# A decoder trunk's prefix pass: the next chunk's projection written between the stages of the current chunk's recurrence

## The chip, the cores and the metric

The kernel runs on the 8 cores of one Trainium2 chip. The batch has 4 sequences of 4096 tokens; each core takes one half of one sequence (2048 tokens). Every core runs the same program and none talks to another. The time is that of the slowest core, in device microseconds, and a run of the kernel before is compared with runs of the kernel after on the same chip.

## The reference, cut to what matters

The model is one layer: a mixer (a gated linear recurrence of 4 heads beside a causal pooling), cross-attention into 256 memory tokens, and a squared-ReLU MLP of width 4096, each behind an RMSNorm, with residual adds. The part that matters here is the recurrence:

```python
h = rmsnorm(x, norm_mix_g[l])
z = jnp.einsum('bsd,de->bse', h, w_in[l])
q_pre, f_pre, i_pre, g_pre, p = jnp.split(z, split_at, axis=-1)
f = lb + (1.0 - lb) * jax.nn.sigmoid(f_pre)
log_f = jnp.log(f)
k = 1.0 - f
# S_t = diag(f_t) S_(t-1) + k_t v_t^T, with v = i_pre;  o_t = S_t^T q_t
state = exp(b_last) * state + einsum('bhsk,bhsv->bhkv', k * exp(b_last - b), v)   # b = cumsum(log_f)
```

The state S is 128 x 128 for each head. A core that has the second half of a sequence needs the state at the end of the first half. It gets it by going over those 2048 tokens itself, computing only k, v and the state, no outputs. This is the **prefix pass**. Cores with the first half go over zeros, since the program is the same for all.

## The kernel before

The program is written as a list of operations for each engine (PE, ACT, DVE, POOL, and SP for loads of x). A small scheduler (`Sched`, lines 68 to 188) records which operation last wrote and last read each buffer and puts semaphore waits ahead of an operation where they are needed. It doesn't reorder: **each engine runs its operations in the order in which the Python code records them**, and an operation that waits holds up everything behind it on its engine. ACT also needs a table load when it goes from Sigmoid to Ln or Exp, or back; Ln and Exp share a table, and copies and squares need none of their own.

The prefix pass (lines 717 to 766) has four chunks of 512 tokens, q = 0 to 3. The layout of one chunk is this:

- **norm_elem** (469): on ACT four squares with a sum (line 460) over blocks of 128 x 1024, then Ln and Exp of the statistics (463, 465); on DVE four products (472) into the buffers `hb`.
- **norm_T** (476): 32 transposes on PE (483) through four PSUM banks, evacuated in turn by ACT (449) and DVE (451) into `hT[q % 2]`.
- **Projection**: four groups "f" of 8 matmuls with N = 512 (proj_B, line 519), each followed by a Sigmoid on ACT (741) and a tensor_scalar on DVE (743) that give k of one head in `kq_k[h]`; then four groups "v" (proj_A, line 528), evacuated by ACT and DVE in turn into `vtok`.
- **Recurrence**, heads 0 and 1 first, then heads 2 and 3, each as a list of seven stages (`pf_front_stages`, 647): Ln of 1 - k (546, ACT); a scan over the 512 tokens (654, DVE); extract of the last column (660, DVE); a small Exp (664, ACT); subtract (669, DVE); a big Exp (580, ACT); product k * exp (595, DVE). Then `pf_pe` (681): transposes (611, PE), their evacuation (449, ACT), and four accumulated matmuls against `vtok` for each head (688, PE). `pf_step` (693) adds the product into the state (698, DVE). Heads 0 and 2 share one set of scratch buffers (`tC`, `tD`, `kd`, `kdT`), heads 1 and 3 the other.

The order before, for each chunk: norm_elem of the next chunk (recorded ahead of this chunk's projection, so that ACT and DVE do it while PE multiplies), loads of x, the projection, norm_T of the next chunk, and then the recurrence of this chunk with nothing beside it. Loads of x go through SP's queue; weights through POOL's queue. At the start the weight loads after the second wait for the first blocks of x, and loads of x for the third and fourth chunk wait for those weight loads to be over, since both are recorded against the buffers of x.

After the prefix come the keys and values of the memory tokens (768 to 792, with a load of two tiles `memst` that lie in the same bytes as `vtok` and the gate buffers), and then two supertiles of mixer, attention and MLP, which take the rest of the time.

## Time and profile before

| | before |
|---|---|
| median of 2 runs | 1374.3 us (1373.93 to 1374.67) |
| the profiled execution | 1373.48 us; span of its slowest core 1371.6 us |
| span of the cores | 1364.6 to 1371.6 us; granted clock 0.858 to 0.867 |
| busy, share of the span | PE 75%, DVE 40%, ACT 36%, PE's weight loads 35%, POOL 23% |
| prefix pass | 0 to 188.1 us: PE busy 91.0, ACT 86.6, DVE 83.1, granted clock 0.78 |
| the rest | 1183.5 us: PE busy 943.5, granted clock 0.87 |

The profile is one execution, read on its slowest core. Busy time is summed over instructions; PE's matmuls overlap in part. The granted clock is the share of full speed (2.4 GHz) that TensorE got; 0.5 is 1.2 GHz. A timeline row gives the start, the length, the engine, the line of the kernel, the operation, how many there were, and in brackets how long the engine had been idle and what it waited for. "SPq" is SP's queue issuing a transfer.

### The profile page before, as it was taken

The page shows a single profiled execution, that of the slowest core. Times are in us where ns is not written, and L with a number is a line of the kernel's source. Part 1 is how long each engine was busy: PE and PEld are TensorE (multiplying, and loading weights), DVE is VectorE, ACT ScalarE, POOL GpSimd, SP SyncE. Part 2 cuts the span into 40 slices and gives each one's busy share as a digit, 9 for nine tenths or more (in the row PEclk, how much of TensorE's full clock was granted, in tenths as well). Part 3 has the DMA queues.
Part 4 walks back from the last instruction along what each step waited for, and adds up shares of the span by engine and source line. Part 5 has one row for each costly group of instructions (what it writes and reads, how often), then busy time and mean ns, then how long its engine had stood idle before and what let it go on. Part 6 is the DMA issues. An engine that isn't in the chain of part 4 may idle for free.

```text
span 1371.6 us, 16701 instructions; the slowest of 8 cores (1364.6 to 1371.6 us)
## 1 busy us (share of the span) xinstructions
PE 1034.5 (75%) x5136; PEld 481.8 (35%) x5136; DVE 544.7 (40%) x863; ACT 495.1 (36%) x949; POOL 309.2 (23%) x320
## 2 busy tenths in 40 slices
PE   1556636937938889999999495487488899999996
PEld 0223323413413334444444242233233344444442
DVE  1545442574575444122122354726843442121133
ACT  2545433562563443111112334724724431111132
POOL 2000001610611003222232341115200032222231
PEclk9777758957957999999999797588589999999998
DMA  9961018000009444082644493000192440735202
GB/s 216 156 198 62 0 47 123 16 1 1 1 1 149 82 62 62 0 124 33 91 63 70 130 186 90 1 0 1 25 161 46 62 62 9 114 48 75 31 31 92
DMA packets 70293, 93.44 MB, mean 68 GB/s; under 512 B 3008, under 2 KB 62528, under 8 KB 70208
## 3 DMA queue, kind: packets, MB, share of 16 engines
q0 software_dynamic: 60992, 61.08, 30.9%
q1 hardware_dynamic: 9216, 31.31, 7.0%
q8 instruction: 43, 0.70, 0.2%
q14 instruction: 42, 0.34, 0.1%
HBM read 145.07 MB, written 8.39 MB: 112 GB/s over the span
## 4 chain that ended last, share of the span: by engine, by line
PE 54%; DVE 12%; ACT 12%; issue 9%; DMA 8%; POOL 4%; SPq 1%; DVEq 1%; ACTq 0%; POOLq 0%
PE bank L528 28%; PE bank L519 21%; DMA sb_wslots<-w_xv 3%; POOL scr L1049 2%; ACT scr L449 2%; DMA sb_xres<-xp 2%; DVE scr L451 2%; DMA sb_xres<-x 1%; ACT scr L460 1%; DVE scr L1021 1%; DMA y<-sb_xres 1%; POOL scr L591 1%; DVE scr L849 1%; DVE scr L472 1%; PE bank L483 1%
## 5 line engine op out<-in xcount | busy, mean ns | idle before, releaser
L528 PE MATMUL bank<-sb_wslots,scr 128*128 128x512 bf16 x1824 | 427.1, 397 | 71.0 <-POOL scr L1049 39.0
L519 PE MATMUL bank<-scr,sb_wslots 128*128 128x512 bf16 (+1 forms) x1952 | 435.4, 384 | 12.0 <-DVE scr L855 7.0
L536 DVE TENSOR_TENSOR sb_xres<-sb_xres,bank 128x512 f32<-128x512 f32 x192 | 131.9, 687 | 446.1 <-PE bank L528 446.1
L528 PEld LDWEIGHTS bank<-sb_wslots,scr 128*128 128x128 bf16 x1824 | 183.6, 102 | 312.9 <-issue 120.0
L519 PEld LDWEIGHTS bank<-scr,sb_wslots 128*128 128x128 bf16 x1952 | 192.0, 100 | 247.9 <-issue 32.0
L1049 POOL TENSOR_TENSOR scr<-scr 128x512 bf16<-128x512 f32 x128 | 144.8, 1131 | 261.4 <-ACT scr L1047 257.8
L1047 ACT ACTIVATE scr<-bank 128x512 f32<-128x512 f32 x128 | 76.2, 597 | 338.1 <-PE bank L519 313.1
L460 ACT ACTIVATE scr<-sb_xres 128x1024 bf16<-128x1024 f32 x80 | 84.6, 1057 | 177.5 <-DVE sb_xres L536 147.9
L472 DVE SCALAR_TENSOR_TENSOR scr<-sb_xres,sb_stat,sb_gain 128x1024 bf16<-128x1024 f32 x64 | 89.3, 1456 | 108.9 <-ACT sb_stat L465 108.9
L483 PE MATMUL bank<-sb_ident,scr 128*128 128x128 bf16 x528 | 41.7, 242 | 77.6 <-DVE scr L472 66.1
L106 POOL DMA_DIRECT2D sb_wslots<-w_ff x32 | 28.5, 890 | 278.4 <-PE bank L528 162.3
L449 ACT COPY scr<-bank 128x512 bf16<-128x512 bf16 (+1 forms) x100 | 57.4, 577 | 72.3 <-PE bank L483 29.2
L611 PE MATMUL bank<-sb_ident,scr 128*128 128x128 bf16 x128 | 18.4, 300 | 73.1 <-DVE scr L595 60.1
L483 PEld LDWEIGHTS bank<-sb_ident,scr 128*128 128x128 bf16 x528 | 37.1, 110 | 84.6 <-issue 81.6
L591 POOL TENSOR_TENSOR scr<-scr,sb_hvec 128x512 bf16<-128x512 bf16 x16 | 18.1, 1131 | 154.6 <-DVE scr L587 149.2
L106 POOL DMA_DIRECT2D sb_wslots<-w_in x10 | 8.8, 885 | 186.6 <-PE bank L779 174.4
L451 DVE COPY scr<-bank 128x512 bf16<-128x512 bf16 (+1 forms) x68 | 28.3, 416 | 54.6 <-ACT scr L449 54.6
L643 ACT ACTIVATE sb_smid<-sb_Sst,sb_hvec 128x128 bf16<-128x128 f32 x128 | 40.5, 391 | 19.3 <-DVE sb_Sst L633 19.1
L820 POOL TENSOR_TENSOR scr<-scr 128x527 f32<-128x527 f32 (+3 forms) x40 | 46.2, 1156 | 3.5 <-POOL scr L820 0.2
L910 PE MATMUL bank<-scr,sb_smid 128*128 128x64 bf16 x128 | 26.7, 211 | 26.8 <-ACT sb_smid L643 20.0
L633 DVE SCALAR_TENSOR_TENSOR sb_Sst<-sb_Sst,sb_hvec,bank 128x128 f32<-128x128 f32 x128 | 37.6, 344 | 8.9 <-PE bank L622 6.3
L611 PEld LDWEIGHTS bank<-sb_ident,scr 128*128 128x128 bf16 x128 | 11.1, 126 | 80.0 <-issue 79.5
(107 smaller groups left out, 755.6 us busy)
## 6 DMA issues: line engine op xcount, KB each, us to landing
sb_wslots<-w_ff POOLq DMA_DIRECT2D x32, 1024.0 KB, 12.9
sb_wslots<-w_in POOLq DMA_DIRECT2D x10, 1024.0 KB, 14.4
sb_xres<-xp SPq DMA_DIRECT2D x16, 512.0 KB, 10.6
sb_xres<-x SPq DMA_DIRECT2D x16, 512.0 KB, 6.2
y<-sb_xres SPq DMA_DIRECT2D x16, 512.0 KB, 3.1
sb_gain<-gains SPq DMA_DIRECT2D x9, 512.0 KB, 7.9
sb_wslots<-w_out POOLq DMA_DIRECT2D x4, 1024.0 KB, 16.5
sb_wslots<-w_xq POOLq DMA_DIRECT2D x4, 1024.0 KB, 14.1
```

Source lines behind the costliest of these rows:

```text
L449: S.op("act", lambda e: e.copy(dst_ap, src_ap), reads=reads, writes=writes)
L451: S.op("dve", lambda e: e.tensor_copy(dst_ap, src_ap), reads=reads, writes=writes)
L460: S.op("act", lambda e, xap=xap, i=i: e.activation(out=hb[i].ap, in_=xap, func=AF.Square, accum_out=st_ap[:, i:i + 1]), reads=[xb], writes ...
L472: S.op("dve", lambda e, xap=xap, i=i: e.scalar_tensor_tensor(hb[i].ap, xap, rs(i), gain_t[gslot][:], ALU.mult, ALU.mult), reads=[xb, stb, ...
L483: S.op("pe", lambda e, bk=bk, kk=kk, i=i, kc=kc: e.transpose(bk.bf[:, kk * 512 + i * 128: kk * 512 + (i + 1) * 128], hb[i].ap[:, kc * 128: ...
L519: S.op("pe", lambda e, bk=bk, kc=kc: e.matmul(bk.f[:, 0:ncols], unit_ap[:, kc, 128 * mchunk:128 * mchunk + 128], hT_src.ap[:, kc, col0:col ...
L528: S.op("pe", lambda e, bk=bk, j=j: e.matmul(bk.f[:, :], lhs_view.ap[:, j, 128 * blk:128 * blk + 128], unit_ap[:, j, :], start=(j == 0), st ...
L536: S.op("dve", lambda e: e.tensor_tensor(xa, xa, bk.f[:, :], ALU.add), reads=[xbuf[blk]], writes=[xbuf[blk], bk.buf])
L643: S.op("act", lambda e: e.activation(out=smid[:, h, j, :], in_=Sst[:, cur, h, :], func=AF.Copy, scale=c.hv[:, 16 + ch:17 + ch]), reads=[S_ ...
L820: S.op("pool", lambda e, dst=dst, cur=cur, sh=sh, lo=lo: e.tensor_tensor(dst.ap[:, lo:528], cur[:, lo:528], cur[:, lo - sh:528 - sh], ALU. ...
L1047: S.op("act", lambda e, bk=bk, rt=rt: e.activation(out=rt.ap, in_=bk.f[:, :], func=AF.Relu), writes=[bk.buf, rt])
L1049: S.op("pool", lambda e, rt=rt, fc=fc, u=u: e.tensor_tensor(u.ap[:, fc, :], rt.ap, rt.ap, ALU.mult), reads=[rt], writes=[u])
```

## The change

The prefix chunks are arranged anew. The start is now: norm_elem(0), norm_T(0), projection(0), then norm_elem(1), norm_T(1). Then for each chunk q two lists are made. The first is the recurrence of chunk q as 18 steps: seven stages of heads 0 and 1, their `pf_pe`, seven stages of heads 2 and 3, `pf_step` of heads 0 and 1, `pf_pe` and `pf_step` of heads 2 and 3. The second is the projection of chunk q + 1 in eight steps (f0 to f3, v0 to v3; a ninth for the halo at chunk 3), then norm_elem(q + 2) and norm_T(q + 2) as one step each, where there are such chunks. `pweave` records one step of the first list and one of the second in turn, until both are used up. Since two chunks are in work at once, k and v have two sets: odd chunks use `kq_q` in place of `kq_k`, and `vtok2`, which is made of the four gate buffers. Both are otherwise used only after the prefix. The operations themselves, their number and their shapes stay the same.

```diff
--- before.py
+++ after.py
@@ -326,7 +326,9 @@
         junk = hb[3]
         PH = ar.cur
         vtok = ar.alloc(4096, BF16, "p (n c) -> p n c", n=4)
-        gate = [ar.alloc(1024, BF16) for _ in range(4)]
+        _gate_blk = ar.alloc(4096, BF16)
+        gate = [View(_gate_blk.ap[:, 512 * h_:512 * h_ + 512], _gate_blk.bufs[h_:h_ + 1]) for h_ in range(4)]
+        vtok2 = View(_gate_blk.ap.rearrange("p (n c) -> p n c", n=4), _gate_blk.bufs)
         mixedT = ar.alloc(8192, BF16, "p (k t) -> p k t", k=8)
         pbuf = [ar.alloc(4 * 528, F32) for g in range(4)]
         kq_k = [ar.alloc(2048, F32) for _ in range(4)]
@@ -543,8 +545,8 @@
             pass
 
         def hg_ln(c):
-            S.op("act", lambda e: e.activation(out=c.Cv, in_=kq_k[c.h].ap, func=AF.Ln, scale=-1.0, bias=1.0),
-                 reads=[kq_k[c.h]], writes=[c.tC])
+            S.op("act", lambda e: e.activation(out=c.Cv, in_=c.kk.ap, func=AF.Ln, scale=-1.0, bias=1.0),
+                 reads=[c.kk], writes=[c.tC])
 
         def hg_scan(c):
             S.op("dve", lambda e: e.tensor_tensor_scan(out=c.Dv, data0=scanmask_t[:], data1=c.Cv, initial=0.0,
@@ -584,16 +586,16 @@
             if main:
                 S.op("dve", lambda e: e.tensor_tensor(qe[h].ap, kq_q[h].ap, c.Cv, ALU.mult),
                      reads=[kq_q[h], c.tC], writes=[qe[h]])
-                S.op("dve", lambda e: e.tensor_tensor(ke[r].ap, kq_k[h].ap, c.Dv, ALU.mult),
-                     reads=[kq_k[h], c.tD], writes=[ke[r]])
+                S.op("dve", lambda e: e.tensor_tensor(ke[r].ap, c.kk.ap, c.Dv, ALU.mult),
+                     reads=[c.kk, c.tD], writes=[ke[r]])
                 ke3 = ke[r].ap.rearrange("p (c j) -> p c j", j=64)
                 kd3 = kd[r].ap.rearrange("p (c j) -> p c j", j=64)
                 S.op("pool", lambda e: e.tensor_tensor(
                     kd3, ke3, c.hv[:, 24:32].rearrange("p (c o) -> p c o", o=1).to_broadcast([128, 8, 64]), ALU.mult),
                     reads=[ke[r], c.hvb], writes=[kd[r]])
             else:
-                S.op("dve", lambda e: e.tensor_tensor(kd[r].ap, kq_k[h].ap, c.Dv, ALU.mult),
-                     reads=[kq_k[h], c.tD], writes=[kd[r]])
+                S.op("dve", lambda e: e.tensor_tensor(kd[r].ap, c.kk.ap, c.Dv, ALU.mult),
+                     reads=[c.kk, c.tD], writes=[kd[r]])
 
         def hg_pe_front(c, main):
             h, r = c.h, c.r
@@ -686,9 +688,9 @@
                 c.pb = next_bank()
                 for n in range(4):
                     S.op("pe", lambda e, c=c, n=n, h=h, r=r: e.matmul(
-                        c.pb.f[:, 0:128], kdT[r].ap[:, n, :], vtok.ap[:, n, 128 * h:128 * h + 128],
+                        c.pb.f[:, 0:128], kdT[r].ap[:, n, :], c.vt.ap[:, n, 128 * h:128 * h + 128],
                         start=(n == 0), stop=(n == 3)),
-                        reads=[kdT[r], vtok], writes=[c.pb.buf])
+                        reads=[kdT[r], c.vt], writes=[c.pb.buf])
 
         def pf_step(cs):
             for c in cs:
@@ -700,9 +702,11 @@
                     reads=[S_b[cur][h], c.hvb], writes=[S_b[nxt][h], c.pb.buf])
                 s_cur[h] = nxt
 
-        def make_hc(h):
+        def make_hc(h, kset=0):
             c = HC()
             c.h = h
+            c.kk = kq_k[h] if kset == 0 else kq_q[h]
+            c.vt = vtok if kset == 0 else vtok2
             c.r = h % 2
             c.hv = hvec[:, h, :]
             c.hvb = hvec_b[h]
@@ -722,47 +726,86 @@
             for i in range(4):
                 load_x_block(xp_d, 512 + 128 * i, 4 + i)
             pump(startup=True)
-            prefix_norm(0)
-            for q in range(4):
-                hTq = hT[q % 2]
-                if q + 1 < 4:
-                    nblks = [4 * ((q + 1) % 2) + i for i in range(4)]
-                    norm_elem([(xres[:, b, :], xbuf[b]) for b in nblks], 0)
+
+            def pweave(A, B):
+                A = list(A)
+                B = list(B)
+                while A or B:
+                    if A:
+                        A.pop(0)()
+                    if B:
+                        B.pop(0)()
+
+            def p_norm_elem(q):
+                blks = [4 * (q % 2) + i for i in range(4)]
+                norm_elem([(xres[:, b, :], xbuf[b]) for b in blks], 0)
                 for i in range(4):
                     blk = 4 * (q % 2) + i
                     if q + 2 < 4:
                         load_x_block(xp_d, 512 * (q + 2) + 128 * i, blk)
                     else:
                         load_x_block(x_d, 128 * blk, blk)
+
+            def p_projA(q):
+                kset = q % 2
+                hTq = hT[q % 2]
                 uf, ufb = W("in_f", 0)
                 ui, uib = W("in_i", 0)
+                L = []
+
+                def fh(h):
+                    kk = kq_k[h] if kset == 0 else kq_q[h]
+                    bk = proj_B(uf, ufb, h, hTq)
+                    S.op("act", lambda e: e.activation(out=kk.ap, in_=bk.f[:, :], func=AF.Sigmoid),
+                         writes=[bk.buf, kk])
+                    S.op("dve", lambda e: e.tensor_scalar(kk.ap, kk.ap, noml_c(h), oml_c(h), ALU.mult, ALU.add),
+                         reads=[kk, small_b], writes=[kk])
+
+                def vn(n):
+                    vt = vtok if kset == 0 else vtok2
+                    bk = proj_A(hTq, n, ui, uib)
+                    evac_copy(vt.ap[:, n, :], bk.f[:, :], [], [bk.buf, vt])
+
                 for h in range(4):
-                    bk = proj_B(uf, ufb, h, hTq)
-                    S.op("act", lambda e, bk=bk, h=h: e.activation(out=kq_k[h].ap, in_=bk.f[:, :], func=AF.Sigmoid),
-                         writes=[bk.buf, kq_k[h]])
-                    S.op("dve", lambda e, h=h: e.tensor_scalar(kq_k[h].ap, kq_k[h].ap, noml_c(h), oml_c(h), ALU.mult, ALU.add),
-                         reads=[kq_k[h], small_b], writes=[kq_k[h]])
+                    L.append(lambda h=h: fh(h))
                 for n in range(4):
-                    bk = proj_A(hTq, n, ui, uib)
-                    evac_copy(vtok.ap[:, n, :], bk.f[:, :], [], [bk.buf, vtok])
+                    L.append(lambda n=n: vn(n))
+                if q == 3:
+                    def halo_p():
+                        up, upb = W("in_p", 0)
+                        for g in range(4):
+                            bk = proj_B(up, upb, g, hTq, ncols=16, col0=496)
+                            S.op("act", lambda e, bk=bk, g=g: e.copy(halo[:, g, :], bk.f[:, 0:16]),
+                                 writes=[bk.buf, halo_b])
+                    L.append(halo_p)
+                return L
+
+            def p_chainB(q):
+                kset = q % 2
+                cs0 = [make_hc(0, kset), make_hc(1, kset)]
+                cs1 = [make_hc(2, kset), make_hc(3, kset)]
+                L = list(pf_front_stages(cs0))
+                L.append(lambda: pf_pe(cs0))
+                L += list(pf_front_stages(cs1))
+                L.append(lambda: pf_step(cs0))
+                L.append(lambda: pf_pe(cs1))
+                L.append(lambda: pf_step(cs1))
+                return L
+
+            p_norm_elem(0)
+            norm_T(4, hT[0])
+            for th in p_projA(0):
+                th()
+            p_norm_elem(1)
+            norm_T(4, hT[1])
+            for q in range(4):
+                other = []
                 if q + 1 < 4:
-                    norm_T(4, hT[(q + 1) % 2])
-                if q == 3:
-                    up, upb = W("in_p", 0)
-                    for g in range(4):
-                        bk = proj_B(up, upb, g, hTq, ncols=16, col0=496)
-                        S.op("act", lambda e, bk=bk, g=g: e.copy(halo[:, g, :], bk.f[:, 0:16]),
-                             writes=[bk.buf, halo_b])
-                cs0 = [make_hc(0), make_hc(1)]
-                cs1 = [make_hc(2), make_hc(3)]
-                for th in pf_front_stages(cs0):
-                    th()
-                pf_pe(cs0)
-                for th in pf_front_stages(cs1):
-                    th()
-                pf_step(cs0)
-                pf_pe(cs1)
-                pf_step(cs1)
+                    other += p_projA(q + 1)
+                if q + 2 < 4:
+                    other.append(lambda q=q: p_norm_elem(q + 2))
+                    other.append(lambda q=q: norm_T(4, hT[q % 2]))
+                pweave(p_chainB(q), other)
                 ckpt(f"prefix{q}")
 
             for mb in range(2):
```

## Rows read from the trace of the kernel before

**Rows 1.** Busy us by stretch: length, PE, PEld, DVE, ACT, POOL, clock, DMA, GB/s.
```profile
116.30:153.90 37.60, 21.89 (x130) 11.33 (x128) 20.42 (x34) 20.14 (x38) 0.00 (x0) 0.73 0.17 56
```

**Rows 2.** Timeline (start, us, engine, line, operation, [idle before]), third chunk's recurrence.
```profile
136.61 1.28 ACT L546 ACT_TABLE_LOAD   x1
...
137.90 1.15 ACT L546 ACTIVATE scr<-scr 128x512 f32<-128x512 f32 x2
...
138.70 2.34 DVE L654 TENSOR_TENSOR_SCAN scr<-sb_ones,scr 128x512 f32<-128x512 bf16 x2 [1.59 <-ACT scr L546]
...
140.96 0.34 DVE L660 COPY sb_hvec<-scr 128x1 f32<-128x1 f32 x2
...
141.49 0.88 DVE L669 TENSOR_SCALAR scr<-scr,sb_hvec 128x512 f32<-128x512 f32 x2 [0.19 <-ACT sb_hvec L664]
...
142.07 1.15 ACT L580 ACTIVATE scr<-scr 128x512 f32<-128x512 f32 x2 [0.47 <-DVE scr L669]
...
143.75 1.08 PE L611 MATMUL bank<-sb_ident,scr 128*128 128x128 bf16 x8 [10.10 <-DVE scr L595]
...
145.15 1.08 PE L688 MATMUL bank<-scr 128*128 128x128 bf16 x8 [0.33 <-ACT scr L449]
...
145.40 1.15 ACT L546 ACTIVATE scr<-scr 128x512 f32<-128x512 f32 x2
...
146.21 2.34 DVE L654 TENSOR_TENSOR_SCAN scr<-sb_ones,scr 128x512 f32<-128x512 bf16 x2 [2.11 <-ACT scr L546]
...
148.99 0.88 DVE L669 TENSOR_SCALAR scr<-scr,sb_hvec 128x512 f32<-128x512 f32 x2 [0.19 <-ACT sb_hvec L664]
```

**Rows 3.** Timeline, fourth chunk's projection.
```profile
153.66 8.84 PE L519 MATMUL bank<-scr,sb_wslots 128*128 128x512 bf16 x32
...
157.35 1.28 ACT L741 ACT_TABLE_LOAD   x1 [4.22 <-PE bank L519]
...
158.65 1.09 ACT L741 ACTIVATE scr<-bank 128x512 f32<-128x512 f32 x2
...
159.35 1.04 DVE L743 TENSOR_SCALAR scr<-scr,sb_small 128x512 f32<-128x512 f32 x2 [5.04 <-ACT scr L741]
...
162.34 7.07 PE L528 MATMUL bank<-sb_wslots,scr 128*128 128x512 bf16 x32
...
167.82 0.59 ACT L449 CAST scr<-bank 128x512 bf16<-128x512 f32 x1 [2.92 <-PE bank L528]
```

**Rows 4.** Timeline, normalisation of the fourth chunk, on ACT then DVE.
```profile
115.50 1.06 ACT L460 ACTIVATE scr<-sb_xres 128x1024 bf16<-128x1024 f32 x1
...
121.07 4.87 DVE L472 SCALAR_TENSOR_TENSOR scr<-sb_xres,sb_stat,sb_gain 128x1024 bf16<-128x1024 f32 x4 [4.29 <-ACT sb_stat L465]
```

**Rows 5.** Timeline, normalisation and transposes of the first chunk.
```profile
26.59 4.87 DVE L472 SCALAR_TENSOR_TENSOR scr<-sb_xres,sb_stat,sb_gain 128x1024 bf16<-128x1024 f32 x4 [5.96 <-ACT sb_stat L465]
...
33.08 0.42 DVE L451 COPY scr<-bank 128x512 bf16<-128x512 bf16 x1 [1.62 <-ACT scr L449]
...
36.68 0.42 DVE L451 COPY scr<-bank 128x512 bf16<-128x512 bf16 x1 [0.78 <-ACT scr L449]
...
37.25 8.75 PE L519 MATMUL bank<-scr,sb_wslots 128*128 128x512 bf16 x32 [2.57 <-DVE scr L451]
```

**Rows 6.** Timeline, a block of x arriving, and the memory tokens' load.
```profile
85.05 1.06 ACT L460 ACTIVATE scr<-sb_xres 128x1024 bf16<-128x1024 f32 x1 [0.18 <-DMA sb_xres<-xp]
...
188.06 0.80 SPq L106 DMA_DIRECT2D scr<-mem  x2
...
191.37 1.06 ACT L460 ACTIVATE scr<-scr 128x1024 bf16<-128x1024 f32 x1 [4.12 <-DMA scr<-mem]
...
192.86 1.06 ACT L460 ACTIVATE scr<-scr 128x1024 bf16<-128x1024 f32 x1 [0.34 <-DMA scr<-mem]
```

**Rows 7.** Busy time by stretch, around a short idle of PE in the mixer.
```profile
256.80:259.20 2.40, 0.00 (x1) 0.03 (x1) 2.25 (x3) 0.05 (x1) 1.95 (x4) 1.00 0.00 0
...
259.20:262.60 3.40, 3.40 (x10) 1.24 (x11) 1.38 (x2) 1.63 (x3) 3.10 (x5) 0.56 0.01 2
```

## The prediction

> **What bounds it now.** I looked first at the cores (all eight within 7 us, so no core is a case of its own), then at the chain of waits, which in the prefix passes through DVE and ACT as often as through PE, then at busy time by stretch. In the third prefix chunk no engine is busy for more than 22 of 37.6 us: PE 21.9, DVE 20.4, ACT 20.1 [rows 1]. So this stage is not bound by an engine but by the order of its work: projection (8.84 + 7.07 = 15.9 us of PE [rows 3]), transposes, then the recurrence of heads 0 and 1 and of heads 2 and 3, in which each small step waits for the one before. From the first Ln to the next projection it is 153.66 - 137.90 = 15.8 us, 17.1 with the table load ahead of it, and PE sits idle 10.1 us in a piece there [rows 2, 3]. The diff wants to lay the next chunk's projection over that. DMA doesn't bound the stage, but for one arrival (below). The rest of the kernel isn't touched; it moves as a block.
>
> What the instructions cost is known. The question is where the in-order queues of ACT and DVE put them, so I walk through one woven chunk with t = 0 at the first projection matmul. Order by pair: Ln / f0; scan / f1; extract / f2; small Exp / f3; subtract / v0; big Exp / v1; product / v2; transposes and state matmuls of heads 0, 1 / v3; Ln of heads 2, 3 / norm_elem(q+2); scan / norm_T; then the rest of heads 2, 3 alone.
>
> **Woven chunk, first half.** The first Ln pair has no table load now (Exp went before it) and is over by 0.6. ACT's next instruction is the Sigmoid of f0, which waits for PE. From rows: its table load starts 3.69 after the first matmul, the Sigmoid at 4.99, DVE's tensor_scalar at 5.69, 0.52 long [rows 3]. Only then come the scans on DVE, though Ln was ready long ago: 6.2 + 2.34 = 8.55; tensor_scalar f1 to 9.07; the first extract is done at 9.24, both at 9.4 [rows 2]. The small Exp now needs the table back: 9.35 + 1.28 + 0.42 (an estimate within the 0.53 from extract to subtract [rows 2]) = 11.05. The Sigmoid of f3, long ready, stands behind it and switches again: 11.05 + 1.28 = 12.33. Its tensor_scalar starts 0.70 later and takes 0.52: 13.55. Subtract 13.55; 0.58 after that the big Exp would start [rows 2], but a fourth switch makes it 14.13 + 1.28 = 15.41; the PE transposes start 1.68 behind it (142.07 to 143.75): **17.1**. PE had finished v2 at 14.16 [rows 3] and idles 2.9 us. Transposes and state matmuls take 145.15 + 1.08 - 143.75 = 2.48, to 19.6 [rows 2], and v3 follows.
>
> **Second half, with a normalisation** (chunks 0 and 1). Ln of heads 2, 3 starts 1.65 after the transposes (143.75 to 145.40), 18.74, ends 19.9. Now norm_elem stands next on both queues: squares and statistics on ACT, 5.57 to the first product on DVE (115.50 to 121.07 [rows 4]): 25.5. Before, this lay under the projection's matmuls; now PE has nothing beside it. The last evacuation of norm_T ends 36.68 + 0.42 - 26.59 = 10.5 after the first product [rows 5]. The scan of heads 2, 3 has slipped in between: products and scan end 4.87 + 2.34 = 7.2 after it, where the first DVE evacuation came at 6.5 (33.08 - 26.59), so +0.7: 25.5 + 11.2 = 36.7. Extract to subtract 0.53: 37.2; subtract to the next projection 153.66 - 148.99 = 4.67: **41.9 us**, against 37.6 now [rows 1].
>
> **Without one** (chunk 2). v3 starts at 19.6. Its clock isn't shown anywhere under just this pattern; the nearest rows are a PE idle of 2.4 us after which the granted clock was 0.56 for the next 3.4 us [rows 7], so I take low: 3.4 (the first eight matmuls of a projection, at the low clock, take 3.69 to ACT's start, some 0.3 of it the handover [rows 3]), against 8 x 0.221 = 1.8 at full clock (7.07 for 32). v3 ends 23.0; its evacuation (0.7 on DVE, an estimate a little above ACT's 0.59 for the same copy [rows 3]) is ahead of the scan: 23.75. Scan to next projection 153.66 - 146.21 = 7.45: **31.2 us** (29.6 at full clock). In the chunks with normalisation v3 is off the path either way.
>
> **Last chunk** alone: Ln starts 0.83 before PE is free (145.40 against 146.23): 15.76 - 0.83 = 14.9, and 0.3 to the issue of the memory load.
>
> **Start.** Projection 0 still begins at 37.25. norm_elem(1) was ahead of it and hidden; now it is behind. ACT is free after v2's evacuation, 37.25 + 14.16 + 0.59 = 52.0; squares to product 5.57 + 1.28 for a table switch = 58.85; product to first matmul 37.25 - 26.59 = 10.66: projection 1 starts at **69.5**. (Now, by one chunk's 37.6 [rows 1] after 37.25, it starts near 74.8, with chunk 0's recurrence done.)
>
> **Sum.** 69.5 + 2 x 41.9 + 31.2 + 14.9 + 0.3 = 199.7, where the memory load is now issued at 188.06 [rows 6]: +11.6 us. Given back: the first memory tile sits on vtok, which chunk 3 no longer reads, so it loads earlier; only the second waits. It should land as the first does now, 3.3 us after its issue in place of 4.8 (191.37 and 192.86 against 188.06): -1.5. After that nothing differs. The profiled execution took 1373.5 us (span 1371.6): 1373.5 + 11.6 - 1.5 = 1383.6; the median of the runs is 0.8 above that execution, so **1384 us**.
>
> **At no cost, and what covers it.** The loads of x move behind later norm_elems on SP's queue. The last block for chunk 2 is squared at 85.05, just landed [rows 6]; its squares in the woven chunk 0 come at 69.5 + 19.9 = 89.4, so the 4 us of spare cover it; if it landed later by more, PE would wait for the difference. What is queued behind it there is the whole of heads 2, 3. POOL does nothing in the stage and its queue gets nothing. The second set (kq_q, the gate block) is first used by others in the mixer. The staging of constants under kq_q is read before the first projection. The PSUM ring of eight: the bank of the state product is read by pf_step(0, 1), which still stands ahead of the matmuls that reuse it.
>
> A rule beside this: rows show that ACT works again 1.30 us after a table load begins (157.35 to 158.65 [rows 3]), and I count 1.28 each. The Trainium skill, "ScalarE: Activation LUTs", What ACT_TABLE_LOAD costs, gives about 2.66 us for every switch, with a drain. By that figure (an estimate) the four switches of each of three woven chunks would add up to 16.6 us to the sum, for about 1401; the trace doesn't agree, as no drain stands between load and Sigmoid.
>
> **Rivals.**
> - *The recurrence hides the projection.* If pieces of PE work truly fell into its waits, three projections of 15.9 us would go, and the exposed normalisation at the start (69.5 against 74.8 - 17.1 = 57.7, where chunk 0's recurrence starts now) would come back: -47.7 + 11.8 = -36: 1373.5 - 36 + 0.8 = 1338 us. It decides if the woven pitch is below some 30 us. For it: PE idles 10.1 us in a piece [rows 2]. Against: each stage shares queues with a projection step, and norm_elem stands alone. In the Trainium skill, "Perfetto Trace Analysis", Optimization Strategy says that interleaving regimes with different contended engines may improve performance; here rows 1 show no contended engine in either. 3%.
> - *Table switches lie in waiting time.* If a load is done before the wait for its operand, those of f0 (1.28), of the small Exp (1.28) and half of that of the big Exp (0.6) fall into ACT's idle time: 3 x 3.1 = 9.4 less, 1375 us, no change. Against: ACT was idle 4.22 us ahead of the load at 157.35, which started only when the matmul was over [rows 3]. 12%.
> - *PE's clock doesn't rise* (the slower side). If the gaps at 14 to 17 and behind v3 keep the granted clock at 1.2 GHz through the next woven projection, v2 ends at 3.69 + 6 x 3.42 = 24.2, not 14.2, and the transposes stand behind it on PE: 24.2 against 17.1, three times 7.1 = 21: 1405 us, 2.2% slower. It decides if the first seven groups take over 17 us. Against: each projection now rises to full clock within its first half (8.84 us for 32 matmuls, then 7.07), behind a recurrence that left PE mostly idle, and a first group behind 2.6 us of idle takes the same 8.75 [rows 3, 5]. 5%, as the seven groups are still one piece of 14 us.
> - *The forecast*: 80%. Its own range is 1379 to 1389: -1.6 for v3's clock, and 1 to 2 us a woven chunk for places in a queue that I misjudged.
>
> **Numbers.** The range of 1374 to 1392 takes in the forecast, the table rival and part of a partly low clock, and leaves out the ends at 1338 and 1405. A measurement of this kernel can tell about 2%, 27 us, from no change: faster by that 3%, slower 4%, within 93%. Inside the 2% I expect a slower kernel (85%).
>
> **What would show it.** Woven chunks of about 42, 42 and 31 us; four ACT table loads in each (two a chunk now); the scans of heads 0, 1 held back to 6 us by the tensor_scalar of f0; PE idle 3 us after v2, and from v3 to norm_T, with the products of norm_elem running alone; projection 1 at 69.5; memory load near 200. Wrong if the woven chunks take under 38 us, or if PE's seven groups take over 17 us.

## The result and the profile after

The changed kernel takes **1388.1 us** (median of 7 runs), the kernel before 1373.4 us in the same comparison: ratio **1.0106, 95% interval 1.0092 to 1.0120**. It is slower by 14.6 us. Medians are over all runs; ratios and their intervals, here and below, use only the runs in which all cores ran alike (1386.0 to 1391.4 us for this kernel). Forecast were 1384, a range of 1374 to 1392, and an effect under 2% on the slower side.

The cores' spans in the profiled execution are 1380.3 to 1386.0 us (before: 1364.6 to 1371.6), their granted clock 0.851 to 0.857 (before: 0.858 to 0.867). Line numbers after the prefix's first edit are two higher than before, and further on more.

The busy times and the clock row of the profile's page after (core 5, span 1385.4 us):

```profile
PE 1049.2 (76%) x5136; PEld 487.9 (35%) x5136; DVE 543.5 (39%) x863; ACT 501.7 (36%) x955; POOL 309.2 (22%) x320
...
PEclk9867756966976999999999798579589999999998
```

PE is busy for 14.7 us more than before (1034.5 us on core 7) with the same 5136 matmuls. That is clock, not work. From core 7 to core 7 it is 16.2 us: 10.5 up to the first matmul of the memory keys, and 5.7 behind it, where the program is the same.

The woven chunks on core 7, the core whose rows stand ahead of the prediction; columns as in [rows 1]. The four stretches are the three woven chunks, from one projection's start to the next, and the last recurrence alone up to the second memory load:

```profile
68.60:109.70 41.10, 25.34 (x128) 12.87 (x129) 19.61 (x33) 22.71 (x41) 0.00 (x0) 0.71 0.47 155
109.70:150.80 41.10, 25.38 (x131) 12.89 (x130) 19.94 (x34) 22.94 (x42) 0.00 (x0) 0.71 0.17 52
150.80:181.80 31.00, 22.38 (x130) 10.61 (x128) 13.55 (x26) 16.78 (x32) 0.00 (x0) 0.78 0.00 1
181.80:197.70 15.90, 4.67 (x32) 2.76 (x32) 10.85 (x21) 7.79 (x17) 0.00 (x0) 0.50 0.10 34
```

No engine is busy for more than 26 of 41 us, as before it was 22 of 37.6 [rows 1]. One woven chunk in its steps (start, length, engine, line, operation, idle before):

```profile
109.08 1.15 ACT L548 ACTIVATE scr<-scr 128x512 f32<-128x512 f32 x2
...
113.10 1.28 ACT L759 ACT_TABLE_LOAD   x1 [2.87 <-PE bank L521]
...
114.40 1.09 ACT L759 ACTIVATE scr<-bank 128x512 f32<-128x512 f32 x2
...
115.56 2.33 DVE L656 TENSOR_TENSOR_SCAN scr<-sb_ones,scr 128x512 f32<-128x512 bf16 x2
...
118.47 1.28 ACT L666 ACT_TABLE_LOAD   x1 [1.25 <-DVE sb_hvec L662]
...
119.77 0.30 ACT L666 ACTIVATE sb_hvec<-sb_hvec 128x1 f32<-128x1 f32 x2
...
120.08 1.28 ACT L759 ACT_TABLE_LOAD   x1
...
121.38 0.60 ACT L759 ACTIVATE scr<-bank 128x512 f32<-128x512 f32 x1
...
123.10 1.28 ACT L582 ACT_TABLE_LOAD   x1 [0.65 <-DVE scr L671]
...
125.97 0.38 PE L613 MATMUL bank<-sb_ident,scr 128*128 128x128 bf16 x4 [2.58 <-DVE scr L597]
...
128.52 3.62 PE L530 MATMUL bank<-sb_wslots,scr 128*128 128x512 bf16 x8
...
128.94 1.05 ACT L462 ACTIVATE scr<-sb_xres 128x1024 bf16<-128x1024 f32 x1
...
134.50 4.87 DVE L474 SCALAR_TENSOR_TENSOR scr<-sb_xres,sb_stat,sb_gain 128x1024 bf16<-128x1024 f32 x4 [1.49 <-ACT sb_stat L467]
...
139.51 3.25 PE L485 MATMUL bank<-sb_ident,scr 128*128 128x128 bf16 x29 [0.93 <-DVE scr L474]
...
148.15 0.59 PE L613 MATMUL bank<-sb_ident,scr 128*128 128x128 bf16 x4 [5.39 <-DVE scr L597]
```

Read it from the top. The projection begins at 109.71. The Sigmoid of f0 stands at the head of ACT's queue and waits for PE; only behind it does DVE reach the scans, at 115.56, though both Ln were done at 110.23. Then come three more table loads of 1.28 us, at 118.47, 120.08 and 123.10. PE waits 2.58 us for the products, makes the transposes at 125.97, and multiplies v3 at the low clock (granted 0.5, 3.62 us for eight matmuls). From 128.94 to 139.51 the normalisation is on the path by itself, and the transposes of heads 2 and 3 come at 148.15. Its rows answer to [rows 2 to 5]: the same durations in another order.

The memory load on core 7, which answers to [rows 6]:

```profile
181.79 15.91 SPq L106 DMA_DIRECT2D scr<-mem  x2
...
201.58 1.06 ACT L462 ACTIVATE scr<-scr 128x1024 bf16<-128x1024 f32 x1 [3.97 <-DMA scr<-mem]
```

The SPq row covers both tiles: SP issues the first at 181.79 and the second at 197.38, where the kernel before issued them at 188.06 and 188.44. The second square follows 4.2 us after its own issue on core 7 (before: 4.4) and 3.3 to 3.4 us after it on the other seven cores (before: 4.2 to 4.7).

### The profile page after: what moved, and what is told of

Same layout as the page of the kernel before. It is cut to its first block, busy times and chain, and to the rows that moved or that the text cites. A ratio compares the mean times of both kernels' runs of the same rounds, so it can differ in the third digit from the quotient of the medians.

```text
span 1385.4 us, 16659 instructions; the slowest of 8 cores (1380.3 to 1386.0 us)
## 1 busy us (share of the span) xinstructions
PE 1049.2 (76%) x5136; PEld 487.9 (35%) x5136; DVE 543.5 (39%) x863; ACT 501.7 (36%) x955; POOL 309.2 (22%) x320
## 4 chain that ended last, share of the span: by engine, by line
PE 55%; DVE 14%; ACT 13%; issue 10%; DMA 4%; POOL 3%; DVEq 1%; ACTq 0%; POOLq 0%; SPq 0%
PE bank L530 27%; PE bank L521 22%; ACT scr L451 3%; DVE scr L474 2%; ACT scr L462 2%; DVE scr L453 2%; POOL scr L1092 2%; DVE scr L1064 1%; DMA sb_xres<-x 1%; PE bank L485 1%; DMA y<-sb_xres 1%; DMA scr<-cst 1%; DVE scr L892 1%; POOL scr L593 1%; PE bank L613 1%
## 5 line engine op out<-in xcount | busy, mean ns | idle before, releaser
L530 PE MATMUL bank<-sb_wslots,scr 128*128 128x512 bf16 x1824 | 436.1, 403 | 71.2 <-POOL scr L1092 38.9
L485 PE MATMUL bank<-sb_ident,scr 128*128 128x128 bf16 x528 | 47.9, 259 | 98.4 <-DVE scr L474 88.6
L485 PEld LDWEIGHTS bank<-sb_ident,scr 128*128 128x128 bf16 x528 | 41.5, 118 | 108.2 <-issue 106.0
L613 PE MATMUL bank<-sb_ident,scr 128*128 128x128 bf16 x128 | 18.1, 293 | 48.4 <-DVE scr L597 34.6
L106 POOL DMA_DIRECT2D sb_wslots<-w_in x10 | 8.8, 886 | 201.2 <-PE bank L822 189.0
L453 DVE CAST scr<-bank 128x512 bf16<-128x512 f32 x32 | 22.0, 688 | 43.0 <-PE bank L530 19.9
## 6 DMA issues: line engine op xcount, KB each, us to landing
sb_xres<-xp SPq DMA_DIRECT2D x16, 512.0 KB, 10.2
```

What stands on the lines that cost most here:

```text
L453: S.op("dve", lambda e: e.tensor_copy(dst_ap, src_ap), reads=reads, writes=writes)
L485: S.op("pe", lambda e, bk=bk, kk=kk, i=i, kc=kc: e.transpose(bk.bf[:, kk * 512 + i * 128: kk * 512 + (i + 1) * 128], hb[i].ap[:, kc * 128: ...
L530: S.op("pe", lambda e, bk=bk, j=j: e.matmul(bk.f[:, :], lhs_view.ap[:, j, 128 * blk:128 * blk + 128], unit_ap[:, j, :], start=(j == 0), st ...
```

## The experiments

Ten kernels ran. The times are medians beside the kernel before, whose own median was 1371.6 us beside e1 to e4, 1372.1 beside e5, e7, b1 and b2, and 1372.6 beside b3 and e8.

**norm_elem put back ahead.**

```diff
+                if q + 2 < 4:
+                    p_norm_elem(q + 2)
...
-                    other.append(lambda q=q: p_norm_elem(q + 2))
```

> The changed kernel with one part put back: norm_elem(q+2) is recorded ahead of the woven chunk, as it was ahead of the projection before. Theory (the normalisation stood alone on ACT and DVE in the second half of a woven chunk): woven chunk 1 gets shorter by only 2 to 4 us (41.1 to about 38), because the 5 us of squares and 4.9 us of products now push back the first Sigmoid and the first scans by some 4 us. Woven chunk 0 gets longer, by 7 to 12 us, because its squares at 69 us now wait for blocks of x that land at 74 to 85 us. In all 2 to 8 us slower than the changed kernel. Rival (the place of the normalisation costs nothing, PE and the switches set the pitch): chunk 1 stays at 41, and chunk 0 too but for the wait.

Measured: 1393.2 us, ratio 1.0158 (1.0134 to 1.0181): by the ratios 7 us above the changed kernel, inside the 2 to 8. Woven chunk 1 took 39.8 us on core 7 (41.1 in the changed kernel), woven chunk 0 50.6 (41.1). In that chunk ACT sat idle for 10.3 us at its first square until x had landed. Both effects are there, but the gain in chunk 1, 1.3 us, is below the 2 to 4 I gave it and about midway between theory and rival: its second half is 5.7 us shorter and its first half 4.3 us longer (transposes at 20.6 us after the start in place of 16.3). In this weave, to move the block as a whole mostly moves the wait.

**No table switches.**

```diff
-                    S.op("act", lambda e: e.activation(out=kk.ap, in_=bk.f[:, :], func=AF.Sigmoid),
+                    S.op("act", lambda e: e.activation(out=kk.ap, in_=bk.f[:, :], func=AF.Exp, scale=0.0),
```

> The changed kernel with the Sigmoid of the prefix projections replaced by an Exp of zero times its input, which leaves the computing of k in the prefix out; the same number and size of instructions, but no table switch is left in a woven chunk (four before). Theory: the transposes of heads 0 and 1 come at 14.2 us after the first projection matmul (behind v2 on PE) in place of 16.3, so each of three woven chunks gets 2.1 us shorter, and the start 1.3: 7 to 8 us less than the changed kernel, about 1380 on a scale where it is 1388. Rival (the switches are what makes the weave lose, 1.28 each or more): 3 x 5.1 = 15 us less or more, 1373 or below.

Measured: 1374.3 us, ratio 1.0020 (1.0004 to 1.0035), so 1.0106 less 1.0020, some 12 us, below the changed kernel. It lies between my 7 to 8 and the rival's 15, so neither was right. The start gained 1.1 us as the mean of the cores (1.3 expected). The woven chunks on core 7:

```profile
69.97:108.43 38.46, 23.26 (x129) 12.23 (x129) 19.69 (x33) 17.41 (x37) 0.00 (x0) 0.73 0.55 169
108.43:147.07 38.64, 23.15 (x130) 12.21 (x129) 20.04 (x34) 17.94 (x38) 0.00 (x0) 0.77 0.20 55
147.07:172.90 25.83, 19.57 (x130) 9.63 (x128) 13.65 (x26) 11.62 (x28) 0.00 (x0) 0.90 0.00 1
```

The first two are 2.6 and 2.5 us shorter, close to the 2.1 expected. The third is 5.2 us shorter. There, PE's rows tell why:

```profile
147.07 8.11 PE L521 MATMUL bank<-scr,sb_wslots 128*128 128x512 bf16 x32
...
150.10 0.60 ACT L759 ACTIVATE scr<-bank 128x512 f32<-128x512 f32 x1 [2.50 <-PE bank L521]
...
160.25 0.38 PE L613 MATMUL bank<-sb_ident,scr 128*128 128x128 bf16 x4
...
162.44 1.89 PE L530 MATMUL bank<-sb_wslots,scr 128*128 128x512 bf16 x8
```

The transposes start at once when v2 is done, PE never idles, and v3 takes 1.89 us, not 3.62: the clock stayed up (0.90 over the chunk, 0.78 in the changed kernel). In this chunk v3's evacuation stands ahead of the scan, so its time is on the path. The gap of 2.6 us on PE, which the table loads make, thus cost itself and 1.7 us more; my 2.1 for this chunk had left that out.

**norm_elem(1) put back ahead of projection 0.**

```diff
+            p_norm_elem(1)
             for th in p_projA(0):
                 th()
-            p_norm_elem(1)
```

> The changed kernel with norm_elem(1) recorded ahead of projection 0, as it was before the change. Theory: projection 1 starts at 57.7 in place of 69.5 us; the squares of chunk 2 then come at 77 and wait for x, whose last block lands at 85 on the odd cores, so 4.2 of the 11.8 us are lost again there (less on the even ones): 7.6 us less than the changed kernel on the slowest core, 1380 where it is 1388. Rival (x sets the pace of the start anyway): nothing gained. Second rival (x has no part): the whole 11.8.

Measured: 1378.4 us, ratio 1.0050 (1.0034 to 1.0066): 7.7 us below the changed kernel by the ratios, 7.6 expected. Projection 1 starts at 55.6 to 58.0 us on the eight cores. Projection 2 starts at 97.0 to 98.9 on four of them and at 101.8 to 103.0 on the other four (1, 2, 5 and 6), which waited for x. Both rivals fall.

**A shift without any weave.** Two kernels with a delay between prefix and memory tokens.

```diff
+            for _ in range(14):      # 8 in the second
+                S.op("act", lambda e: e.activation(out=hb[3].ap, in_=gain_t[0][:], func=AF.Square),
+                     reads=[gain_b[0]], writes=[hb[3]])
             norm_tile([(memst[mb].ap, memst[mb]) for mb in range(2)], 1, hT[0])
```

> The kernel before with 14 squares of a gain row (about 1 us each on ACT, 4 us of them under the memory load) put between the last prefix chunk and the memory tokens' squares; nothing of the prefix is touched. It shifts the rest by about 9.7 us. Theory (the rest does not move as a block: the granted clock after the short idles of PE in attention depends on where the kernel stands in time): the total grows by more than the shift, 12 to 15 us, with PE's 64 matmuls of the attention output at about 16.5 us in place of 14.0 in one or both tiles. Rival (the extra time in the rest comes from what the new prefix does): the total grows by 9.7 us and attention takes what it took.

> As e4_delay14 with 8 squares: by the 0.96 us pitch of a square and the 11.4 us that 14 of them measured, the shift is 5.7 us. If the rest's granted clock is what adds to a shift, the total grows by 6 to 11 us, more than 5.7 where the 64 matmuls of the attention output take 16.5 us, and just 5.7 to 6.9 where they take 14.0. Rival (a shift moves the rest as a block): 5.7 whatever attention does.

The load and the second square with 14, core 7:

```profile
188.76 0.80 SPq L106 DMA_DIRECT2D scr<-mem  x2
...
204.95 1.06 ACT L460 ACTIVATE scr<-scr 128x1024 bf16<-128x1024 f32 x1
```

The second square comes 16.2 us after the issue in place of 4.8 [rows 6]: a shift of 11.4, not 9.7. Measured in all: 1389.5 us, ratio 1.0126 (1.0099 to 1.0153), or +17.3 us (13.6 to 21.0). With 8 the shift is 4.5 (9.3 in place of 4.8), measured 1379.7 us, ratio 1.0062 (1.0043 to 1.0080), or +8.5 (5.9 to 11). Both totals grow by more than the shift. The first attention output took 16.5 to 16.6 us in both, as the theory wanted, on every core that shows it in one piece, against 13.97 before; one such row of the first kernel:

```profile
483.86 16.59 PE L528 MATMUL bank<-sb_wslots,scr 128*128 128x512 bf16 x64 [3.73 <-DVE scr L1024]
```

In the second supertile the same work took 13.97 us on some cores and 15.66 or 16.5 on others, in both kernels and before. And in the one profiled execution of each, the median core took no longer from the memory keys to the end (1170.5 and 1169.3 us) than before (1170.1). So how much of the surplus is due to the shift isn't settled, as the next kernel shows too.

**Two buffer sets, nothing woven.**

```diff
+                if q + 1 < 4:
+                    p_norm_elem(q + 1)
+                for th in p_projA(q):
+                    th()
+                if q + 1 < 4:
+                    norm_T(4, hT[(q + 1) % 2])
+                for th in p_chainB(q):
+                    th()
```

> The changed kernel's buffers (two sets for k and v) with the order of before: normalisation of the next chunk, projection, transposes, recurrence, nothing woven. Theory (the second buffers and the moved loads cost nothing, the order is all): the time of the kernel before, within 3 us. Rival (the second set costs): 4 us or more above it.

Measured: 1374.2 us, ratio 1.0011 (0.9997 to 1.0024). It is within the 3 us, and the second set costs nothing that can be told. But its first attention output also took 16.5 us on the six cores where it is shown, with the memory keys starting at 193.4 to 201.2 us, as before the change (194.9 to 201.4). So a shift is not what decides. Nor does this row alone decide the total: the median core's way from the memory keys to the end was 1170.1 us, as before, since later stages gave the loss back.

**Another order for the same overlap.** Three kernels, each built on the one before. b1_reorder records the f matmuls apart from their Sigmoids, which wait until the end of the chunk, puts the v groups (vn) first, and splits norm_elem into its squares, set singly, and the statistics and products behind everything. b2_reorder_x also issues the third and later weight loads behind x, and takes chunk 0's squares early too. b3_spread also records the v evacuations (vev) apart from their matmuls (vmm), and sets statistics and products where their operands are there. The loop in b1_reorder (a: stages of heads 0 and 1; b: of heads 2 and 3; -) and in b3_spread (+), cut:

```diff
-                vn(0)
-                a[0](); a[1](); esq(0)
-                a[2](); a[3]()
-                vn(1)
-                a[4](); a[5](); b[0](); a[6]()
-                vn(2)
...
+                a[0]()
+                vmm(0)
+                a[1](); sq(0); a[2](); a[3]()
+                vmm(1)
+                vev(0); a[4](); a[5](); b[0](); a[6](); vev(1)
+                vmm(2)
...
+                sq(3); stats(); vev(3); prods(0)
+                b[4](); b[5](); pf_step(cs0)
+                fmm(1)
+                sig(0); prods(1); b[6](); prods(2); prods(3)
```

> The same overlap with another order: norm_elem(1) ahead of projection 0; in a woven chunk the v groups first (their copies need no table), the stages of both head pairs beside them with Exp's table kept, the squares of the next normalisation one by one in ACT's gaps, PE's transposes and state matmuls apart with a projection group between them, and the four Sigmoids together at the end. Theory (the weave lost by its order on the in-order queues, not by the idea): two table switches in place of four, woven chunks of about 25 us (20 without normalisation) in place of 41 and 31, but chunk 0 waits for x until 85 us: the memory load is issued near 160 in place of 198 and the total is 1340 to 1355. Rival (the recurrence's own latency and three busy engines leave nothing to hide): woven chunks stay above 35 us and the total above 1370.

> The kernel b1_reorder, and the four weight loads that only the memory tokens need are recorded behind the loads of x for chunks 2 and 3, so those no longer wait for them. Theory (x arrives late because its load waits for those weights): chunk 0 falls to 25 us as well, memory load issued near 145, total 12 to 16 us below b1_reorder. Rival (the DMA engines are full until 85 us in any order): no gain.

> b2_reorder_x with the pieces spread further: the evacuation of v0 behind the first Ln and small Exp (it held ACT until v0 was done), squares, statistics and products of the next normalisation all ahead of the product of heads 2, 3, and the first Sigmoid ahead of the last transposes' evacuation. In b2_reorder_x a woven chunk takes 35 us, of which the last 12.7 (statistics to the next projection) have only the normalisation in them. Theory (these 12.7 us are what stands alone): woven chunks of 25 to 28 us, memory load 14 to 20 us earlier, total 1340 to 1352. Rival (ACT and DVE, each about 20 us busy a chunk and handing over at every step, are the bound at 35): total as b2_reorder_x, 1363.

| | time | ratio to before | woven chunks 0, 1 |
|---|---|---|---|
| b1_reorder | 1365.0 | 0.9954 (0.9939 to 0.9968) | 39.8, 35.6 us (core 7) |
| b2_reorder_x | 1363.5 | 0.9943 (0.9928 to 0.9958) | 36.8, 36.7 us (core 7) |
| b3_spread | **1344.8** | **0.9798 (0.9782 to 0.9815)** | 32.2, 30.9 us (core 7) |

b1_reorder was to reach 1340 to 1355 us with chunks of 25, and did not: its chunks stayed above 35 us, as its rival said, though the total is below the rival's 1370. In b2_reorder_x the squares in chunk 0 no longer stand at its end (3.0 us less there), and the first matmul of the memory keys comes 4.2 us sooner as the mean of the cores; the total fell by 1.5 us, not 12 to 16, as the median core took 5.4 us longer behind it (1173.7 in place of 1168.3 us, one execution each). What was left shows in the rows of b2_reorder_x (here core 1, its slowest):

```profile
94.34 5.34 PE L530 MATMUL bank<-sb_wslots,scr 128*128 128x512 bf16 x24 [2.51 <-DVE scr L453]
...
96.32 0.58 ACT L451 CAST scr<-bank 128x512 bf16<-128x512 f32 x1 [2.65 <-PE bank L530]
...
96.92 1.28 ACT L548 ACT_TABLE_LOAD   x1
...
98.22 1.15 ACT L548 ACTIVATE scr<-scr 128x512 f32<-128x512 f32 x2
...
109.09 0.69 DVE L453 CAST scr<-bank 128x512 bf16<-128x512 f32 x1 [4.32 <-PE bank L530]
...
116.69 0.21 ACT L754 ACTIVATE sb_stat<-sb_stat 128x4 f32<-128x4 f32 x1
...
118.70 4.87 DVE L762 SCALAR_TENSOR_TENSOR scr<-sb_xres,sb_stat,sb_gain 128x1024 bf16<-128x1024 f32 x4
...
123.71 3.05 PE L485 MATMUL bank<-sb_ident,scr 128*128 128x128 bf16 x29 [0.98 <-DVE scr L762]
...
129.47 7.03 PE L530 MATMUL bank<-sb_wslots,scr 128*128 128x512 bf16 x24 [2.71 <-DVE scr L453]
```

ACT evacuates v0 at 96.32, ahead of the first Ln: I had recorded it so, and the recurrence waits for a projection group again. DVE does the same at 109.09: it waits 4.32 us for v3, and the scan of heads 2 and 3, whose Ln was done at 104.9, stands behind. The statistics come at 116.69, last of all, and from the products at 118.70 to 129.47 nothing but the normalisation holds up the next projection. In b3_spread all three are gone, with no other operation and no other size:

```profile
88.74 7.03 PE L530 MATMUL bank<-sb_wslots,scr 128*128 128x512 bf16 x24 [3.61 <-DVE scr L453]
...
89.38 1.15 ACT L548 ACTIVATE scr<-scr 128x512 f32<-128x512 f32 x2
...
101.06 0.21 ACT L754 ACTIVATE sb_stat<-sb_stat 128x4 f32<-128x4 f32 x1
...
101.67 1.28 DVE L761 SCALAR_TENSOR_TENSOR scr<-sb_xres,sb_stat,sb_gain 128x1024 bf16<-128x1024 f32 x1 [2.19 <-ACT sb_stat L756]
...
103.44 1.15 ACT L582 ACTIVATE scr<-scr 128x512 f32<-128x512 f32 x2 [1.88 <-DVE scr L671]
...
109.47 2.48 DVE L761 SCALAR_TENSOR_TENSOR scr<-sb_xres,sb_stat,sb_gain 128x1024 bf16<-128x1024 f32 x2
...
114.03 1.95 PE L485 MATMUL bank<-sb_ident,scr 128*128 128x128 bf16 x32
```

Ln comes at 89.38, 0.6 us after the projection's start. The scan of heads 2 and 3 (96.09 in the trace) no longer stands behind v3. The statistics stand at 101.06, ahead of heads 2 and 3's big Exp, and norm_T's transposes run at 114.03 without a gap. The chunk is 30.9 us, above the 25 to 28 expected, the time 1344.8, inside 1340 to 1352. This kernel beats both the kernel before and the changed one. Against the changed kernel the first matmul of the memory keys comes 43.3 us sooner on core 7 (166.8 in place of 210.2): 12.1 of them in the start, 8.9 and 10.2 in the two woven chunks with a normalisation, 12.1 in what follows. What each of the moves in b3_spread is worth alone was not measured.

**Weights behind x, in the kernel before.**

```diff
-            pump(startup=True)
+            pump(startup=True, upto=3)
...
+                if q == 1:
+                    pump(startup=True)
```

> The kernel before with nothing woven, only the four weight loads for the memory tokens recorded behind the loads of x for chunks 2 and 3. Theory (half of the cores wait for x in chunk 1, and the slowest core is one of them, so the change loses less on these than on the others): the cores that had projection 2 at 116 us now have it at 111, and the time falls by 3 to 5 us. Rival (x arrives late by bandwidth, not by order): no change.

Measured: 1372.6 us, ratio 1.0021 (0.9990 to 1.0052): no gain. The interval allows one of 1.4 us at most, so the 3 to 5 us forecast did not come. Yet the rival is wrong as well: projection 2 starts at 110.5 to 112.7 us on all eight cores, where before it was 116 to 117 on four of them, so x had been late by order. Part of this was lost again at once: the first tile of the memory tokens is squared 3.8 to 4.9 us after its issue in place of 3.3 to 3.8, and the first matmul of the memory keys comes only 1.2 us sooner as the mean (the latest core at 198.0 in place of 201.4). Why the total kept nothing even of that is open.

## Why the prediction was right, and where it was off

The time came out 4 us above the forecast and the effect at 14.6 us in place of 10.1. The prefix is right in its mechanism and within 1.4 us on core 7; what was missing lies behind the prefix, and the range of 18 us was wide enough for it. Term by term:

- **Start.** Projection 1 at 69.5 forecast, 68.6 measured on core 7; projection 0 had begun 0.8 us earlier. Put back ahead of projection 0, the normalisation gave 12 us at projection 1 and 7.7 us in the time, by e3_start.
- **Woven chunks with normalisation.** 41.9 forecast, 41.1 measured twice. The first half came out 0.8 us shorter (transposes at 16.3 after the start, 17.1 forecast); every step of it is in its forecast place in the queues. The 4 table loads of 1.28 us stand there, and ACT goes on 1.30 us after one begins, again with no drain behind it. The Trainium skill, "ScalarE: Activation LUTs", What ACT_TABLE_LOAD costs, counts some 2.66 us for each switch, drain included; the trace doesn't agree, neither where ACT had been idle (113.10 to 114.40) nor where it was at work until 120.07 (120.08 to 121.38). e1_norm_first shows that another place for the whole block hides little of it in this weave; in b3_spread, set in pieces, it is hidden, beside other moves.
- **Woven chunk without.** 31.2 forecast, 31.0 measured; v3 at the low clock, as I took it (3.62 us).
- **Last chunk and load.** 15.2 us forecast from the end of the third to the issue, 15.6 measured. The memory load was to be issued at 199.7 and came at 197.4. Its square was to follow 3.3 us later: so it did on seven cores (3.3 to 3.4), on core 7 it took 4.2. The second square was thus forecast at 203.0 and came at 201.6, where before it was at 192.86.
- **x covered.** No square waited for x in the changed kernel. It even took up a wait that the kernel before had: on four cores (1, 3, 5, 7) projection 2 started at 116 to 117 us, on the others at 111. I had written that no core is a case of its own, by the spans alone; I had read core 7, one of the first four, and took its 188.06 for all. On the even cores the change costs 3.3 us more as the mean: the first matmul of the memory keys moved by 12 to 14 us there and by 8.7 to 12.6 on the odd ones, 11.7 as the mean of all. That it was the odd cores is of this execution: with the same prefix, cores 0, 3, 4 and 7 waited in e4_delay14 and 0, 2, 5 and 7 in e5_delay8, each time one of every pair 0 and 1, 2 and 3, 4 and 5, 6 and 7.
- **"After that nothing differs": this step failed.** From the first matmul of the memory keys to the end the median core took 1170.1 us before and 1173.5 after. The sum was 10.1 us, the measured effect 14.6. Of the 4.5 between them some 1.6 come ahead of the memory keys (a mean shift of 11.7, from the even cores) and 3.4 here, as far as one execution each can tell. By the slowest core, which sets the time, it is more one-sided: its first matmul of the memory keys came at 210.5 (core 1) in place of 201.4 us (core 7), 9.0 later, and the rest took 1175.6 in place of 1170.2 us, 5.4 longer, where the forecast had nothing. So the two errors partly cancelled: 1.1 us too much in the prefix, 5.4 too little behind it. The place is seen in attention of the first supertile, which adds 4 to 5 us to the lag of each of the four cores compared (0, 1, 3 and 7). Its two output projections on core 7, before and after:

```profile
469.66 13.97 PE L528 MATMUL bank<-sb_wslots,scr 128*128 128x512 bf16 x64 [3.73 <-DVE scr L1021]
...
514.34 15.66 PE L528 MATMUL bank<-sb_wslots,scr 128*128 128x512 bf16 x64 [3.74 <-DVE scr L1021]
```

```profile
479.40 16.54 PE L530 MATMUL bank<-sb_wslots,scr 128*128 128x512 bf16 x64 [3.73 <-DVE scr L1064]
...
526.65 16.81 PE L530 MATMUL bank<-sb_wslots,scr 128*128 128x512 bf16 x64 [3.73 <-DVE scr L1064]
```

Same idle of 3.73 us ahead, same 64 matmuls, 13.97 us in one and 16.54 in the other, since the granted clock fell to 0.5 from about 478 to 484 us after the change and stayed at 1.0 before it. In these two executions all eight cores show the same as core 7 in this first projection, though their own shifts differ by 5 us. What decides it stays open. A pure delay had it (e4_delay14, e5_delay8), a kernel with no shift had it too (e7_seq), e2_one_table hadn't; in e1_norm_first, e3_start, b1_reorder, b2_reorder_x and e8_before_x some cores had it and others not. Later stages add or give back some us again, each core on its own. The median rest lay between 1167.4 (e1_norm_first, e8_before_x) and 1173.7 us (b2_reorder_x) over the twelve kernels, in one profile each, so the 3.4 us is no more than what untouched code varies by from kernel to kernel.
- **The rivals.** Table switches in waiting time (12%): false, those of f0, of the small Exp and of the big Exp start only when the operand is there (2.87, 1.25 and 0.65 us idle ahead of the loads at 113.10, 118.47 and 123.10). A clock that doesn't rise (5%): false, the seven groups took 13.7 us on core 7 and 15.0 on core 0, not over 17. The recurrence hides the projection (3%): false for this order; b3_spread's 1344.8 shows that it was a question of order. I had written that no engine is contended, and that holds there too: b3_spread's woven chunk 1 takes 31 us with PE, DVE and ACT busy for 20 to 22.

## What to carry to other kernels

Before weaving two chains into in-order queues, write the queue of each engine down and walk it: a ready step behind one that waits for another engine is what the weave costs, and the longest block that is recorded as one step is what stays exposed. Break such a block up and put each piece where its operand is already there, and group functions by activation table. An overlap that came out slower may need only another order of the same operations.

## What the runs showed of the hardware

- An idle of 2.6 us on PE, after 14 us of work, cost 1.7 us more on the eight matmuls behind it (3.62 against 1.89 us), through the granted clock.
- The same idle of 3.73 us at the same place was followed by a low clock in some kernels, and on some cores of one execution, and not in others, worth 2.6 us each time.
- A table load took 1.28 us, started only when the operand of the function behind it was there, and ACT went on 1.30 us after its start.
- A load of x was held up by weight loads that had only been recorded as readers of its buffer; freeing it moved projection 2 by 5 us on the four cores that had waited, and the total by nothing that can be told. Before, one core of each pair waited, and which one differed between executions.
